# Differential attention in a decoder block: one unit's scores between P V products, and the sublayer scaling on GpSimd

## What was changed

In a step, TensorE now computes the scores of the first unit, the MID piece, the P V products of the first unit of the step before, then the scores of the second unit, the P V products of the second, and the POST piece. The mask products move to a function of their own, called right after each unit's scores. The sublayer scaling is two GpSimd products over the whole block, by the power in place and then by the weights, instead of four VectorE operations in the following step. VectorE's combination of the next block waits until GpSimd has read the last one, and a step's epi1 has no epi4 ahead of it.

```diff
@@ pool_diff
             pool.tensor_tensor(out=t.d_rms[:, :], in0=t.d_vr[:, :], in1=t.nhalf[:, 0:4], op=ALU.pow).then_inc(s.d_pow, 1)
+            pool.wait_ge(s.d_pow, e + 1)
+            pool.tensor_tensor(out=t.d_o[:, :, :], in0=t.d_o[:, :, :],
+                               in1=t.d_rms[:, :].rearrange("p (a b) -> p a b", b=1).to_broadcast([128, 4, 128]),
+                               op=ALU.mult).then_inc(s.d_scl, 1)
+            pool.wait_ge(s.d_scl, e + 1)
+            if e >= 2:
+                pool.wait_ge(s.d_dt[e % 2], 16 * (e // 2))
+            pool.tensor_tensor(out=t.d_n[e % 2][:, :, :], in0=t.d_o[:, :, :],
+                               in1=t.sublnB[:, :].rearrange("p (a b) -> p a b", a=1).to_broadcast([128, 4, 128]),
+                               op=ALU.mult).then_inc(s.d_nrm, 1)
@@ pe_diff_scores, and the new pe_diff_mask
+    if j < 0:
+        i.then_inc(s.d_sc, 1)
+
+
+def pe_diff_mask(pe, t, s, g):
+    qb, kt = UNITS[g % NU]
+    j = kt - 4 * qb
     if j >= 0:
         for m in range(2):
-            i = pe.matmul(banks[m][:, off:off + 128], lhsT=t.idb[:, :], rhs=t.umask[:, :], start=False, stop=True)
-    i.then_inc(s.d_sc, 1)
+            i = pe.matmul(t.ps[2 * (g % 2) + m][:, 128 * j:128 * j + 128], lhsT=t.idb[:, :], rhs=t.umask[:, :], start=False,
+                          stop=True)
+        i.then_inc(s.d_sc, 1)
@@ pe_diff
         if h < 8:
             pe_diff_scores(pe, t, s, 2 * p)
-            if p == 0:
-                pe.wait_ge(s.r_osb, 64)
-            pe_diff_scores(pe, t, s, 2 * p + 1)
+            pe_diff_mask(pe, t, s, 2 * p)
         if p == 0:
+            pe.wait_ge(s.r_osb, 64)
             pe.wait_ge(s.r_gst, 64)
         pe_diff_pieces(pe, t, s, p, MID)
...
         if p >= 1:
             pe_diff_pv(pe, t, s, 2 * p - 2)
+        if h < 8:
+            pe_diff_scores(pe, t, s, 2 * p + 1)
+            pe_diff_mask(pe, t, s, 2 * p + 1)
+        if p >= 1:
             pe_diff_pv(pe, t, s, 2 * p - 1)
         pe_diff_pieces(pe, t, s, p, POST)
@@ dve_diff_epi2
     dve.wait_ge(s.d_oall, e + 1)
+    if e:
+        dve.wait_ge(s.d_nrm, e)
@@ dve_diff_epi4 and its call in dve_diff
-def dve_diff_epi4(dve, t, s, e):
-
-    dve.wait_ge(s.d_pow, e + 1)
-    if e >= 2:
-        dve.wait_ge(s.d_dt[e % 2], 16 * (e // 2))
-    for j in range(4):
-        i = dve.scalar_tensor_tensor(out=t.d_n[e % 2][:, j, :], in0=t.d_o[:, j, :], scalar=t.d_rms[:, j:j + 1],
-                                     in1=t.sublnB[:, :], op0=ALU.mult, op1=ALU.mult)
-    i.then_inc(s.d_nrm, 1)
...
-    for p in range(8 * NS + 3):
+    for p in range(8 * NS + 2):
...
-        if epi_at(p - 3) is not None:
-            dve_diff_epi4(dve, t, s, epi_at(p - 3))
         if epi_at(p - 1) is not None:
             dve_diff_epi1(dve, t, s, epi_at(p - 1))
```

More of the change, by code:

```diff
@@ L1980, in semaphores @@
     s.d_z, s.d_mset, s.d_pj, s.d_ev, s.d_sc, s.d_exp, s.d_pv = (one(n) for n in ("d_z", "d_mset", "d_pj", "d_ev", "d_sc", "d_exp", "d_pv"))
-    s.d_e, s.d_oall, s.d_o_, s.d_sq, s.d_var, s.d_pow, s.d_nrm = (one(n) for n in ("d_e", "d_oall", "d_o_", "d_sq", "d_var", "d_pow", "d_nrm"))
+    s.d_scl, s.d_e, s.d_oall, s.d_o_, s.d_sq, s.d_var, s.d_pow, s.d_nrm = (one(n) for n in ("d_scl", "d_e", "d_oall", "d_o_", "d_sq", "d_var", "d_pow", "d_nrm"))
     s.d_tr, s.d_dst, s.d_ali, s.d_dt = one("d_tr"), one("d_dst"), two("d_ali"), two("d_dt")
```

## What the kernel has to compute

```python
def diff_attention(q, k, v, lam):
    # q, k: (B, H, 2, S, dh) float32; v: (B, H, S, dv); H 8, S 2048, dh 64, dv 128
    def block(i):
        ...
        bias = -slopes[:, None, None] * dist
        s = jnp.einsum('bhmqd,bhmkd->bhmqk', qb, k) * scale + bias[None, :, None]
        s = jnp.where(dist >= 0, s, -jnp.inf)
        p = jax.nn.softmax(s, axis=-1)
        a = p[:, :, 0] - lam * p[:, :, 1]
        return jnp.einsum('bhqk,bhkd->bhqd', a, v)
...
do = diff_attention(dq, dk_, dv_, lam)
do = rmsnorm(do, diff_subln[l]) * (1.0 - lam_init)
y_diff = do.reshape(B, S, DIFF_V_W).astype(x.dtype) @ w_diff_out[l]
```

## Where the time went without the edit

| | |
|---|---|
| time, median of 3 (lowest, highest) | 2418.5 us (2417.8, 2419.6) |
| profiled execution: its own time | 2422.7 us |
| profiled execution: span of the slowest core | 2421.2 us |
| spans of the eight cores | 2407.2 to 2421.2 us |
| granted TensorE clock, mean | 0.97 |
| PE / DVE / ACT / POOL busy | 93% / 43% / 35% / 11% |
| attention on the slowest core | about 1034 to 1518 us of the span |
| in that stretch: PE / ACT / DVE / POOL busy | 442.8 / 288.6 / 207.1 / 54.6 us of 484 |

### Its profile

How to read it: one execution, slowest core, us unless ns; L and a number is a source line. 1 busy time by engine, 2 the same in 40 slices (tenths; PEclk the granted TensorE clock), 3 DMA queues, 4 the chain that set the end, 5 groups by cost and what they waited for, 6 DMA issues and landing times.

```text
span 2421.2 us, 38982 instructions; the slowest of 8 cores (2407.2 to 2421.2 us)
## 1 busy us (share of the span) xinstructions
PE 2262.9 (93%) x13888; PEld 1131.9 (47%) x13888; DVE 1038.5 (43%) x1842; ACT 837.9 (35%) x1247; POOL 258.2 (11%) x273
## 2 busy tenths in 40 slices
PE   4899999999999999899999998799999999999986
PEld 3344444443444444455555555344444444444433
DVE  3423143356656566634444444222226432255255
ACT  4410101145555555355456666111115401100122
POOL 1000000021111111211011111000003000000021
PEclk8899999999999999999999999899999999999988
DMA  9865553831031402212222325977852224230002
GB/s 219 115 81 76 70 77 47 108 50 18 10 59 39 70 19 32 34 46 30 30 32 32 32 32 64 181 178 197 214 173 43 35 36 70 35 53 14 5 26 114
DMA packets 148842, 169.24 MB, mean 70 GB/s; under 512 B 46696, under 2 KB 127592, under 8 KB 144048
## 3 DMA queue, kind: packets, MB, share of 16 engines
q0 software_dynamic: 111088, 85.01, 27.6%
q1 hardware_dynamic: 37568, 81.74, 11.1%
HBM read 226.56 MB, written 20.97 MB: 102 GB/s over the span
## 4 chain that ended last, share of the span: by engine, by line
PE 84%; DVE 6%; DMA 3%; issue 3%; ACT 2%; POOL 1%; DVEq 0%; another core or an unknown queue 0%; SPq 0%; POOLq 0%; ACTq 0%
PE psum L587 12%; PE psum L559 12%; PE psum L565 12%; PE psum L894 9%; PE psum L1535 5%; PE psum L891 4%; PE psum L1522 4%; PE psum L1273 4%; PE psum L1322 3%; PE psum L1300 3%; PE psum L1277 2%; PE psum L1551 2%; PE psum L1586 2%; DMA xs<-x 2%; PE psum L430 1%
## 5 line engine op out<-in xcount | busy, mean ns | idle before, releaser
L559 PE MATMUL psum<-hT,wA 128*128 128x512 bf16 x1408 | 334.2, 380 | 9.1 <-DMA wA<-w_ffn_in 6.5
L617 ACT ACTIVATE sa<-psum 128x512 bf16<-128x512 f32 x176 | 104.7, 596 | 674.5 <-PE psum L559 674.5
L565 PE MATMUL psum<-hT,wA 128*128 128x512 bf16 x1408 | 333.1, 379 | 0.0
L627 DVE TENSOR_TENSOR actb<-psum,sa 128x512 bf16<-128x512 f32 x176 | 121.4, 691 | 479.2 <-PE psum L565 468.9
L587 PE MATMUL psum<-actb,wB 128*128 128x512 bf16 x1408 | 317.9, 385 | 2.0 <-DVE actb L627 2.0
L636 DVE SCALAR_TENSOR_TENSOR xT<-psum,gatef,xT 128x512 f32<-128x512 f32 x256 | 191.7, 750 | 125.9 <-PE psum L587 112.0
L587 PEld LDWEIGHTS psum<-actb,wB 128*128 128x128 bf16 x1408 | 139.4, 99 | 179.3 <-issue 24.9
L1374 ACT ACTIVATE d_P<-psum,abias 128x1024 bf16<-128x1024 f32 x200 | 185.5, 983 | 107.6 <-PE psum L1308 63.0
L559 PEld LDWEIGHTS psum<-hT,wA 128*128 128x128 bf16 x1408 | 136.9, 98 | 174.6 <-issue 12.8
L565 PEld LDWEIGHTS psum<-hT,wA 128*128 128x128 bf16 x1408 | 138.0, 98 | 166.8 <-issue 1.1
L1322 PE MATMUL psum<-d_V,d_P 128*128 128x129 bf16 x2176 | 153.9, 223 | 17.6 <-DVE d_oall L1402 17.6
(11 more groups left out here) (153 smaller groups left out, 2665.2 us busy)
## 6 DMA issues: line engine op xcount, KB each, us to landing
m_g<-ret_sp SPq DMA_DIRECT2D x32, 1024.0 KB, 6.1
wA<-w_ffn_in POOLq DMA_DIRECT2D x20, 1024.0 KB, 17.5
wC<-w_cond POOLq DMA_DIRECT2D x14, 1024.0 KB, 11.7
wB<-w_ffn_out POOLq DMA_DIRECT2D x10, 1024.0 KB, 17.5
m_din<-diff_sp SPq DMA_DIRECT2D x12, 768.0 KB, 8.1
xs<-x SPq DMA_DIRECT2D x16, 512.0 KB, 11.7
ret_sp<-r_gst SPq DMA_DIRECT2D x16, 512.0 KB, 2.8
out<-ost SPq DMA_DIRECT2D x16, 512.0 KB, 2.7
```

The lines of the kernel that those rows point to most:

```text
L559: a = pe.matmul(pa[:, :], lhsT=wa[:, kc, ft * 128:(ft + 1) * 128], rhs=t.hT[:, kc, tsl(tb)], start=kc == 0, stop=kc == KC - 1)
L565: b = pe.matmul(pb[:, :], lhsT=wb[:, kc, ft * 128:(ft + 1) * 128], rhs=t.hT[:, kc, tsl(tb)], start=kc == 0, stop=kc == KC - 1)
L627: dve.tensor_tensor(out=t.actb[c % 2][:, ft, tsl(tb)], in0=t.ps[2 + n % 2][:, :], in1=t.sa[n % 2][:, :], op=ALU.mult).then_inc(s.f_act[i], 1)
```

## Measured

Change in run time: -1.3%.

| | before | after |
|---|---|---|
| time, median | 2419.1 us (4 runs) | 2387.5 us (4 runs) |
| ratio to before | | 0.987, 95% interval 0.9853 to 0.9887 |
| spans of the eight cores | 2407.2 to 2421.2 us | 2376.7 to 2386.2 us |
| attention on core 3, first score product to last P V product | 480.3 us | 449.9 us |
| VectorE / ScalarE / GpSimd busy, slowest core | 1038.5 / 837.9 / 258.2 us | 1005.2 / 851.7 / 332.0 us |

The kernel is 31.6 us faster, and attention alone is 30.4 us shorter on core 3. On the eight cores attention took 480.2 to 483.8 us before and 449.4 to 450.0 us after. The rest of each core's span changed by between 6 us less and 7 us more, 1.5 us more on average.

What follows compares the result with a forecast made beforehand. TensorE was taken as the limit in attention. Terms: -15 accumulators, -8 projection bank, -1 exponentials, +1.5 end of stage, +19 passages, in sum -3.5, so 2415 us, between 2403 and 2427.

Steps and rivals of the forecast that it cites:

- The waits for the emptied accumulators: TensorE's P V products in attention: emptying starts some 2.4 us earlier, saving 2.2 us seven times, 15 us of 17.6.
- The waits for the projection bank's evacuation: TensorE's waits for d_K, d_Q and d_V: about 0.4 us more to evacuate the single bank, 8 us off 10.8.
- The waits for the exponentials: TensorE in attention: waits for the exponentials may give back 1 us.
- The passages between 64-row and 128-row products: TensorE in attention: about 0.11 us each way, added in 90 steps at 0.21 us, 19 us more.
- GpSimd and the end of the stage: GpSimd's two products, some 1.4 us each, delay the last transpose and the merge's loads by about 1.5 us.
- The way to the slower side: VectorE held waiting for GpSimd, evacuation waits don't shrink, passages cost in full: near 2426 us; chance of slower 0.22.

## Looking back

### Why the prediction was wrong

The prediction said 2415 us, 3.5 us of gain; measured were 2387.5 us and 31.6 us. Main cause, shown by the runs: the change took 43.2 us of waits and 8.2 us of half-clock time off TensorE in attention, where I had counted 24 us of waits and no clock, while the price that I put against them, some 20 us of passages between 64-row and 128-row products, was right. The steps that failed are three terms of the sum: the waits for the projection bank and for the exponentials were taken too small, and the clock was left out. Most of the gain lies with VectorE emptying the accumulators earlier: the scaling moved to GpSimd alone took 23.9 us off attention (20.6 us where it stayed on VectorE and was only put behind the emptying), TensorE's new order alone 6.8 us, 30.7 together. The figures below are of core 3 and from start to start of TensorE's products, unless they say otherwise.

- The waits for the emptied accumulators, forecast at 15 us less because the emptying no longer stands behind the scaling: right, 13.8 us less (18.8 to 5.0). It is the order on VectorE that does it: with the emptying put ahead of the scaling, and the scaling left on VectorE, the kernel took 2397.4 us, with the scaling moved to GpSimd alone 2396.8 us. The 2.4 us by which the emptying was to start earlier are more than the two terms named for it, 1.14 and 1 us; at a stall VectorE waited 1.35 us for the power and then took 1.14 us, 2.5 in all.
- The clock, not in the prediction at all: this step was missing. Behind the stalls of 2.5 to 2.8 us TensorE ran at half clock, in five stretches of attention, 23.9 us long in all. The extra time of the products at half clock cost attention 11.9 us before and 3.7 us after, of which some 2.5 us lie at its start in both: 8.2 us of the gain. With useless products put into the stalls, attention shrank by 9.3 us with 14.9 us more of work in it, and the granted clock there was 1.00 instead of 0.77 to 0.89. The row of the timeline was there to see: sixteen 128-column products in 1.91 us behind a stall, 1.06 elsewhere.
- The waits for the projection bank's evacuation, forecast at 8 us less: mis-sized, 16.4 us less (22.6 to 6.2). I took the listed 10.8 us for the whole. A listed product runs 0.166 us beyond the point at which the next can start, so of 60 waits, 34 of them of only 0.20 us, 21 were listed, and each of those too short. With the first projection piece of a step moved ahead of its scores, and nothing else changed from the kernel before, these waits fell by 21.0 us and the kernel took 2385.3 us, a ratio of 0.9851.
- The waits for the exponentials, forecast at 1 us less without a reason: wrong, 13.0 us less (14.3 to 1.3). The second unit's scores waited for the exponential of the unit two before, while P V products that were ready stood behind them. With the exponentials of the units of 512 queries cut to 256 of them from the second head on, and the P V products left to read old values in the rest, the score waits fell by 12.4 us; the new order alone took 12.8 us of them away with all of ScalarE's work left.
- The passages between 64-row and 128-row products, forecast at 90 x 0.21 = 19 us more: right, 20.1 us more, 192 passages of about 0.1 us (447 to 639; the count of steps was 96, not 90). The Trainium skill ("TensorEngine Tiling (Array Packing)", "Key Properties") states that a change of the tiling mode drains TensorE; the trace agrees in that every passage costs time, 0.099 us on entry and 0.109 us on exit.
- GpSimd and the end of the stage, forecast at 1.5 us more: no such cost can be told. The time behind attention was 894 to 903 us over the eight cores before and 895 to 902 us after. The two products took 1.04 and 1.27 us, and the merge's first load was waited for 9.1 to 11.9 us, within the 8.2 to 13.9 us of before.
- The way to the slower side, VectorE held by GpSimd so that the evacuation waits stay, set at 2426 us: it exists but is small. VectorE waits 11.0 us for GpSimd's result, seven times; each of five heads has one evacuation that comes behind the work held back by it and costs TensorE about 0.5 us, 2.7 us of the 6.2 left. By the forecast's own terms this way ends at 2423 us, since only the 8 us of evacuation waits drop out of the sum.

In all: -13.8 - 8.2 - 16.4 - 13.0 + 20.1 + 0.8 of small items = -30.5, beside 30.4 us measured in attention.

The row of VectorE's wait, after, slowest core (1034 to 1485 us):

```profile
DVE d_o L1433 <- POOL d_n L1219: 11.0, 7, 1.7
```

What stays open: why the clock fell behind some stalls and not behind others. In the kernel before it fell behind five of seven on core 3, and behind six on core 1. The length of a stall does not settle it: the second, of 2.5 us on both cores, was followed by half clock on core 1 and not on core 3, and with the new order alone one of 3.2 us was not followed by it while one of 2.4 us was. In the kernel after, where the stalls are gone, the clock fell once more, behind a wait of 1.1 us near the end of attention, with one of 0.7 us just before it. With the first projection piece ahead of the scores, seven stalls of 1.7 to 2.7 us were left, and only two short half-clock stretches followed, 6.8 us in all on core 3. The passages' price was read from the trace in all eight kernels; no run changed it by itself.

### What to carry to other kernels

Sum an engine's waits from start to start of its instructions, against the spacing of undisturbed ones, before putting a price on a reordering: here the idle rows showed 37 us of the 56 us that attention waited, and the short waits that recur every step were the ones left out. A stall of the matrix engine can cost more than itself, by what its clock does afterwards; look at the granted clock in the few microseconds behind it. And when two pieces of work share one bank, put enough other work between them to cover the turnaround. Here it was 1.33 us from the start of the last product into the bank to the start of the next piece's first; 0.21 us of that is the product itself, so 1.12 us of other work are needed, and the P V products gave 0.90. Among the orders that do this, one that adds no passage between 64-row and 128-row products is the cheaper: moving the first projection piece ahead of the scores, one line of the kernel before, took 33.9 us off attention, where the whole change took 30.4.

### What the runs showed of the hardware

- Entering 64-row products after 128-row ones cost TensorE 0.099 us, leaving them 0.109 us (0.099 us behind the d_XQ,d_XK products), with mask products, projection pieces and P V products alike, whether or not a semaphore is waited for (639 passages in the kernel after).
- Useless work can make a kernel faster: 70 products of 512 columns, 14.9 us, put into stalls gave a ratio of 0.9957, since they took up time that was waited anyway (the accumulator waits fell by 15.1 us) and 9.2 us of half-clock cost went away.
- As listed, GpSimd's product of 128x512 float32 by four broadcast columns took 1.04 us, and the one by a broadcast row with bfloat16 output 1.27 us, against 1.36 us for the add of two whole tiles in the norm.
